# Recurrence and merge of a hybrid decoder layer written as one stage of twelve turns, with fp16 parts in the merge and fill weights split on ScalarE and VectorE

## Chip, core and metric

One NeuronCore of one Trainium2 chip runs the whole layer. The metric is the device time in microseconds (us). A profiled execution gives the span from its first to its last instruction, and a trace of every instruction. Engines: TensorE (PE; PEld is its weight load), VectorE (DVE), ScalarE (ACT), GpSimd (POOL), SyncE (SP), which only starts transfers. Each has its own instruction queue and works it off in order.

## The reference

16 meta tokens are set in front of 1024 tokens of width 1024. One layer follows, then a final norm:

```python
xn = rmsnorm(h, attn_norm_g); proj = xn @ w_in          # q k v iq ik iw | hq hf hi hg | ga gh
att = dsa_attention(...)                                # index scores, top-256 keys, softmax
f = lb + (1 - lb) * sigmoid(hf); kk = 1 - f             # recurrence, 4 heads of 128 x 128
state = exp(b_last) * state + (kk * exp(b_last - b)).T @ v
o = (q * exp(b)) @ state + masked pairs @ v
hgr = rms(o) * hgrn_norm_g * silu(hg)
mix = sigmoid(ga) * (att @ w_up_attn) + sigmoid(gh) * (hgr @ w_up_hgrn)
h = h + mix @ w_out
h = h + moe(rmsnorm(h, ffn_norm_g))                     # router, top 4 of 32 experts
```

## The kernel before

The kernel is a row of stages with a barrier between them; each opens its own buffers and semaphores, and each engine's program is written out by hand. Rows are handled in nine tiles of 128 (`NT`), the merge in the eight that hold real tokens (`OT`).

`stage_project` (0 to 142 us) normalizes the rows, keeps them transposed in fp16 parts (`xnT`) and computes the attention columns of the projection. A product in fp16 parts is three: high x high, high x low part of the weight, low x high (`PARTS_XW`), the weights scaled by 256 (`WS`).

`stage_attention` (142 to 917) works tile i for softmax, tile i + 1 for the selection of keys and tile i + 2 for index scores at once. Between its own products TensorE has a fixed list of fill products (`fill`, `room`, `ends`): the 4096 other columns of the projection in eight groups of 512 (`FCHUNKS`), 68 units in all. Their weights come in halves of four row blocks. A half is loaded and then split into parts by GpSimd alone, in `split_half`: it scales (L557), casts (L560) and subtracts (L562), and then starts the next load. SyncE loads the rows of each tile, and in each of the first eight turns it also stores a block of 600 zero rows (`scratch_y`, L535), needed by the experts.

`stage_hgrn` (917 to 1188) runs the recurrence, one tile a turn, in a hardware loop. TensorE transposes q and f (`turn`), then does the keys, the masked pairs, 16 outer products kst x v (L1277) into four banks, and 32 output products (L1285 and L1287), a block of 32 rows each. VectorE updates the state between them. The result is stored in `scratch_hgr`.

`stage_merge` (1188 to 1507) loads it again with the attention rows and the gates: two branch products (L1448), gating and sum on VectorE, a product with `w_out` (L1463), the residual, the norm, the stored rows in parts, and the router's logits (L1475). The steps are skewed over the loop: branches of tile i, output product of tile i - 1, router of tile i - 2. Its matmul operands are fp32; the trace shows two records for each such product.

`stage_route`, `stage_experts` and `stage_combine` follow.

## Time and profile before

| | |
|---|---|
| runs shown | 2905.76 us median of 3 (2897.53 to 2906.57) |
| profiled execution | 2900.24 us, span 2898.7 us, granted clock 0.902 |
| TensorE busy | 2460.0 us (85%) |
| VectorE, ScalarE, GpSimd busy | 1989.8, 1450.5, 474.6 us |
| project / attention / recurrence / merge | 142 / 775 / 271 / 319 us |
| route, experts and combine | from 1507 to 2899 us |

A share of busy time is an average over stages with different limits, so each stage has to be read by itself. A granted clock of 1.00 is 2.4 GHz on TensorE, 0.50 is 1.2 GHz. A busy TensorE at 0.50 does half of what it could.

### The profile page before, as it was taken

Reading aid. Unit: us, or ns where it says so; the run is one execution under the profiler, and the core shown is the slowest. Engines: PE = TensorE matmul, PEld = TensorE weight load, DVE = VectorE, ACT = ScalarE, POOL = GpSimd, SP = SyncE. Lnnn points to the kernel's source line nnn. Section 1 sums busy time; section 2 is a strip of 40 time slices with the busy share of each in tenths; the row PEclk is TensorE's granted clock in tenths of the full one; section 3 lists DMA queues with packets and bytes.
Section 4 is the critical chain, followed back from the end, with each engine's and each line's share of the span. In section 5 each row is a group of like instructions: output and inputs, shape, how many; then the busy total and the mean of one; then the engine's idle time right before and its main releaser. Section 6 shows DMA issues by size and latency. Waiting matters only on the chain. (4 is left out here: it accounts for less than half of the span.)

```text
span 2898.7 us, 64217 instructions
## 1 busy us (share of the span) xinstructions
PE 2460.0 (85%) x25881; PEld 1926.5 (66%) x25881; DVE 1989.8 (69%) x2687; ACT 1450.5 (50%) x2055; POOL 474.6 (16%) x400
## 2 busy tenths in 40 slices
PE   6829999988986787799973999999999999999940
PEld 5714555544554344344443999999999999999940
DVE  4156899888852554122235888888888999999936
ACT  4012332322223332122213787788888899999831
POOL 0071444321300000000004311111010000000013
PEclk9958999999997775699976999999999999999975
DMA  5291432111002212222117999999999999999947
GB/s 185 81 290 52 122 108 81 55 44 41 33 26 89 64 47 72 104 80 87 65 45 213 338 326 324 327 336 341 352 347 354 362 403 399 400 401 401 394 148 275
DMA packets 171750, 594.97 MB, mean 205 GB/s; under 512 B 20368, under 2 KB 26136, under 8 KB 170584
## 3 DMA queue, kind: packets, MB, share of 16 engines
q1 hardware_dynamic: 139640, 487.90, 46.6%
q0 software_dynamic: 31968, 105.12, 10.7%
q8 instruction: 97, 1.59, 0.2%
q14 instruction: 45, 0.37, 0.0%
HBM read 510.37 MB, written 82.58 MB: 205 GB/s over the span
## 5 line engine op out<-in xcount | busy, mean ns | idle before, releaser
L1953 DVE SCALAR_TENSOR_TENSOR e_w<-e_raw,e_w 128x2048 f16<-128x2048 f32 x384 | 876.2, 2289 | 119.3 <-ACT e_w L1949 114.9
L1949 ACT ACTIVATE e_w<-e_raw 128x2048 f16<-128x2048 f32 x384 | 739.0, 1937 | 148.5 <-PE e_acc L2113 98.3
L2113 PE MATMUL e_acc<-e_xT,e_w 128*128 128x128 f16 (+2 forms) x12288 | 764.4, 224 | 5.7 <-ACT e_yT L2309 2.1
L2113 PEld LDWEIGHTS e_acc<-e_xT,e_w 128*128 128x128 f16 x12288 | 754.4, 98 | 8.0 <-DVE e_w L1953 2.3
L2113 PE MATMUL e_acc<-e_a,e_w 128*128 128x128 f16 (+2 forms) x6144 | 385.6, 225 | 3.7 <-DVE e_a L2209 3.7
L2113 PEld LDWEIGHTS e_acc<-e_a,e_w 128*128 128x128 f16 x6144 | 376.8, 98 | 3.9 <-DVE e_w L1953 3.9
L880 PE MATMUL a_ps_x<-a_fw,xnT 128*128 128x512 f16 x840 | 201.8, 382 | 0.0
L880 PE MATMUL a_ps_l<-a_fw,xnT 128*128 128x512 f16 x792 | 190.2, 383 | 9.6 <-ACT a_fst L773 9.6
L661 DVE MAX8 a_top<-a_score 128x8 f32<-128x272 f32 (+6 forms) x224 | 188.6, 842 | 5.8
L662 DVE MATCH_REPLACE8 a_score<-a_top,a_score 128x272 f32<-128x272 f32 (+6 forms) x224 | 184.9, 826 | 0.0
L880 PEld LDWEIGHTS a_ps_l<-a_fw,xnT 128*128 128x128 f16 x792 | 78.2, 101 | 93.8 <-issue 19.7
L880 PEld LDWEIGHTS a_ps_x<-a_fw,xnT 128*128 128x128 f16 x840 | 83.8, 102 | 82.5 <-issue 4.3
L684 DVE CUSTOM_DVE_ANT_0 a_lg<-a_ps_l,a_drop 128x144 f32<-128x144 f32 (+7 forms) x64 | 49.4, 772 | 128.2 <-PE a_ps_l L843 112.9
L765 ACT COPY a_pT<-a_ps_t 128x512 f32<-128x512 f32 (+3 forms) x112 | 55.4, 494 | 160.1 <-PE a_ps_t L853 160.1
L749 ACT ACTIVATE a_rel<-a_ps_x 128x144 f32<-128x144 f32 (+7 forms) x64 | 42.5, 664 | 181.6 <-PE a_ps_x L831 150.7
L569 POOL DMA_DIRECT2D scratch_proj<-a_fst x68 | 37.1, 546 | 488.3 <-ACT a_fst L773 476.0
L1463 PE MATMUL m_ps_o<-w_out,m_mixT 128*128 128x512 f32 x256 | 114.9, 608 | 2.5 <-ACT m_mixT L1496 2.5
L831 PE MATMUL a_ps_x<-a_ikT,a_iqT 128*128 128x512 f32 (+4 forms) x224 | 86.1, 504 | 32.8 <-ACT a_rel L749 30.8
L2001 POOL DMA_INDIRECT e_xg<-scratch_xn,e_idx x44 | 86.6, 1969 | 165.9 <-DMA e_idx<-scratch_token 161.6
L865 PEld LDWEIGHTS a_ps_o<-a_val,a_pT 128*128 128x128 f32 x704 | 92.1, 200 | 14.9 <-ACT a_pT L765 7.5
L334 PE MATMUL p_acc<-p_wp,xnT 128*128 128x266 f16 x864 | 101.8, 280 | 0.0
L334 PEld LDWEIGHTS p_acc<-p_wp,xnT 128*128 128x128 f16 x864 | 85.3, 99 | 15.4
(292 smaller groups left out, 3094.8 us busy)
## 6 DMA issues: line engine op xcount, KB each, us to landing
e_raw<-in_w_gate SPq DMA_DIRECT2D x128, 1024.0 KB, 8.2
e_raw<-in_w_up SPq DMA_DIRECT2D x128, 1024.0 KB, 7.0
e_raw<-in_w_down SPq DMA_DIRECT2D x128, 1024.0 KB, 7.3
scratch_y<-a_start SPq DMA_DIRECT2D x8, 2400.0 KB, 16.7
scratch_proj<-a_fst POOLq DMA_DIRECT2D x68, 256.0 KB, 2.3
a_fraw<-in_w_in POOLq DMA_DIRECT2D x16, 1024.0 KB, 6.1
m_gate<-scratch_proj SPq DMA_DIRECT2D x8, 1024.0 KB, 4.9
scratch_y<-e_yr POOLq DMA_DIRECT2D x16, 512.0 KB, 7.5
```

What stands on the lines that cost most here:

```text
L334: last = pe.matmul(acc[:, b, 0:CW], xnT[:, xp, k, t * P:(t + 1) * P], wp[:, u % 2, wq, k, :], start=(k == 0 and p == 0), stop=(k == KT - 1 ...
L661: ch.link(dve.max(top8[:, :], s))
L662: ch.link(dve.match_replace(s, top8[:, :], s, TAKEN))
L765: act.copy(pT[:, n % 2, 4 * g:4 * g + k, :], ps_t[:, 0:k * P].rearrange("p (m t) -> p m t", m=k)).then_inc(s_te, 1)
L831: last = pe.matmul(ps_x[:, c // 512, 0:e - c], iqT[:, i % 2, h, :], ikT[:, FRONT + c:FRONT + e], start=True, stop=True)
L865: last = pe.matmul(ps_o[:, h * HD:(h + 1) * HD], pT[:, n % 2, t, :], val[:, t, v:v + HD], start=(t == 0), stop=(t == i))
L880: last = pe.matmul(fill_bank(u), xnT[:, xp, k, t * P:(t + 1) * P], fw[:, c % 2, wq, k, :], start=(k == 0 and p == 0), stop=(k == KT - 1 an ...
L1463: last = pe.matmul(ps_o[:, n, :], mixT[:, k, :], wo[:, k, n * 512:(n + 1) * 512], start=(k == 0), stop=(k == KT - 1))
L1949: act.activation(w[:, n % RING, 0, :, :], raw[:, n % RAW, :, :], ACT.Copy, scale=WS).then_inc(s_hi, 1)
L1953: dve.scalar_tensor_tensor(out=w[:, n % RING, 1, :, :].rearrange("p k f -> p (k f)"), in0=raw[:, n % RAW, :, :].rearrange("p k f -> p (k f ...
L2001: pool.indirect_dma_start(out=xg[0:h, a_, :], out_offset=None, in_=scr["xn"], in_offset=bass.IndirectOffsetOnAxis(ap=idx[0:h, a_:a_ + 1], ...
L2113: last = pe.matmul(bank[:, o:o + cap], w[:, n % RING, wp, k, f * P:(f + 1) * P], x[:, s * KPB + k, xp, 0:cap], start=first, stop=done)
```

## The change

**Fill weights.** GpSimd no longer computes on them. For each half ScalarE writes the high part with its scale in one instruction (`split_hi`), VectorE writes the rest in one (`split_lo`), and GpSimd only starts the next load (`next_half`). The first halves are split between the first tiles' work, the others at the end of the head in which the last unit of a group ended. The eight zero stores go out with the last four row tiles, two each.

**One stage.** `stage_recur` takes the place of `stage_hgrn` and `stage_merge`. It has twelve turns, written out without a loop. In turn t the engines handle tile t's inputs (gates, running sum, scaling), tile t - 1's recurrence, the merge of tile t - 3 (which is the row tile two behind the recurrence's, since the merge has no tile for the front rows) and the norm and router of t - 4. The result of the recurrence stays in SBUF (`res`) and goes to the merge directly. The products with `w_up_attn`, `w_up_hgrn` and `w_out` are in fp16 parts; the sixteen weight row blocks are loaded through a ring of four buffers and split in turns 0, 1 and 2. PSUM: the state's outer products have two banks in place of four, the merge has two for its products and one for its transposes. GpSimd's queue starts the merge's loads and stores.

```diff
-            def split_half(c, half):
-                k = slice(4 * half, 4 * half + 4)
-                raw = fraw[:, half, :, :].rearrange("p k f -> p (k f)")
-                pool.wait_ge(s_fw[half], 16 * (c + 1))
-                pool.tensor_scalar(raw, raw, WS, None, ALU.mult).then_inc(s_fsc, 1)
-                pool.wait_ge(s_fsc, 2 * c + half + 1)
-                hi, lo = (fw[:, c % 2, part, k, :].rearrange("p k f -> p (k f)") for part in range(2))
-                pool.tensor_copy(hi, raw).then_inc(s_fhi, 1)
-                pool.wait_ge(s_fhi, 2 * c + half + 1)
-                pool.tensor_tensor(lo, raw, hi, ALU.subtract).then_inc(s_flo, 1)
-                pool.wait_ge(s_flo, 2 * c + half + 1)
-                load_half(c + 1, half)
+            def next_half(c, half):
+                pool.wait_ge(s_flo, 2 * c + half + 1)
+                load_half(c + 1, half)
...
+        def zeros(i):
+            part, first = NT // 2, NT - NT // 2
+            return range((i - first) * ZERO_DMAS // part, (i + 1 - first) * ZERO_DMAS // part) if i >= first else ()
...
+                if i < EARLY:
+                    next_half(i, 0)
+                    next_half(i, 1)
...
+            def split_lo(c, half):
+                raw, hi, lo = half_of(c, half)
+                dve.wait_ge(s_fhi, 2 * c + half + 1)
+                dve.scalar_tensor_tensor(out=lo, in0=raw, scalar=WS, in1=hi, op0=ALU.mult,
+                                         op1=ALU.subtract).then_inc(s_flo, 1)
             dve.wait_ge(s_tab, 16)
             rope(0)
+            split_lo(0, 0)
+            split_lo(0, 1)
             rope(1)
...
+                    for place in range(3):
+                        for u in ends.get((i, h, place), ()):
+                            for half in range(2):
+                                if u - half in last_of and last_of[u - half] + 2 < FCHUNKS:
+                                    split_lo(last_of[u - half] + 2, half)
...
+            def split_hi(c, half):
+                raw, hi, _ = half_of(c, half)
+                act.wait_ge(s_fw[half], 16 * (c + 1))
+                last = act.activation(hi, raw, ACT.Copy, scale=WS)
+                last.then_inc(s_fhi, 1)
...
-def stage_hgrn(nc, io, scr, ident, wa, wh, wo, s_w):
-def stage_merge(nc, io, scr, ident, wa, wh, wo, s_w, lg):
+def stage_recur(nc, io, scr, ident, lg):
...
+        WROWS, WRING = 2 * KH + KT, 4
+        SPLIT_IN = (range(0, 4), range(4, 10), range(10, 16))
+        TURNS = NT + 3
...
+            def load_w(k):
+                name, r = ("w_up_attn", k) if k < KH else ("w_up_hgrn", k - KH) if k < 2 * KH else ("w_out", k - 2 * KH)
+                if k >= WRING:
+                    sp.wait_ge(s_wlo, k - WRING + 1)
+                sp.dma_start(big[:, k % WRING, :], io[name][0, r * P:(r + 1) * P, :]).then_inc(s_w[k % WRING], 16)
...
+            for t in range(NT):
+                if t + 1 < NT:
+                    load_qf(t + 1)
+                    load_hg(t + 1)
+                if 1 <= t:
+                    load_v(t)
+                if t < 2:
+                    for k in SPLIT_IN[t + 1]:
+                        load_w(k)
...
+            for t in range(2, TURNS):
+                m, x, n = merged(t), normed(t), merged(t + 1)
+                if n is not None:
+                    if n:
+                        pool.wait_ge(s_bt, 2 * n - 1)
+                    pool.dma_start(br[:, :], scr["att"][rows_in(n), :]).then_inc(s_br, 16)
+                    if n:
+                        pool.wait_ge(s_mix, n)
+                    else:
+                        pool.wait_ge(s_wlo, WROWS)
+                    pool.dma_start(gate, scr["proj"][rows_in(n), C_GA:IN_COLS].rearrange("p (g c) -> p g c", g=2)
+                                   ).then_inc(s_gate, 16)
+                if x is not None:
+                    pool.wait_ge(s_xs, x + 1)
+                    pool.dma_start(scr["xn"][rows_of(x), :], xs[:, :, :].rearrange("p c d -> p (c d)")).then_inc(s_xns, 16)
+                if m is not None:
+                    pool.wait_ge(s_h2, m + 1)
+                if n is not None:
+                    pool.dma_start(hin, scr["h"][rows_in(n), :]).then_inc(s_hin, 16)
+                if m is not None:
+                    pool.dma_start(scr["h2"][rows_of(m), :], h2).then_inc(s_h2s, 16)
...
+            def split_lo(k):
+                dve.wait_ge(s_whi, k + 1)
+                dve.scalar_tensor_tensor(out=wsp[:, 1, k, :], in0=big[:, k % WRING, :], scalar=WS, in1=wsp[:, 0, k, :],
+                                         op0=ALU.mult, op1=ALU.subtract).then_inc(s_wlo, 1)
+            def branch_lo(m, j):
+                dve.wait_ge(s_bth, 2 * m + j + 1)
+                dve.tensor_tensor(brT[:, j, 1, :, :], ps_t.rearrange("p (k t) -> p k t", t=P),
+                                  brT[:, j, 0, :, :], ALU.subtract).then_inc(s_btl, 1)
...
+            for t in range(TURNS):
+                i, r, m, x = tile_in(t), recurred(t), merged(t), normed(t)
+                if i is not None:
+                    forget(i)
+                if t < len(SPLIT_IN):
+                    for k in SPLIT_IN[t]:
+                        split_lo(k)
+                if m is not None:
+                    branch_lo(m, 0)
+                if x is not None:
+                    variance(x)
+                if r is not None:
+                    mask(r)
+                if m is not None:
+                    branch_lo(m, 1)
+                if i is not None:
+                    running_sum(i)
+                if m is not None:
+                    gate_attention(m)
+                if r is not None:
+                    states(r, (0, 1))
+                if x is not None:
+                    norm(x)
+                if m is not None:
+                    gate_recurrence(m)
+                if r is not None:
+                    states(r, (2, 3))
+                if x is not None:
+                    bias(x)
+                if m is not None:
+                    mix_lo(m, 0)
+                    mix_lo(m, 1)
+                if r is not None:
+                    normalize(r)
+                if i is not None:
+                    scale(i)
+                if m is not None:
+                    add(m)
...
+            for t in range(TURNS):
+                i, r, m, x = tile_in(t), recurred(t), merged(t), normed(t)
+                if i is not None:
+                    sigmoids(i)
+                if t < len(SPLIT_IN):
+                    for k in SPLIT_IN[t]:
+                        split_hi(k)
+                if m is not None:
+                    branch_hi(m, 0)
+                    gates(m)
+                if x is not None:
+                    squares(x)
+                act.preload_act_table_set("natural_log_exp_and_others")
+                if i is not None:
+                    logs(i)
+                if m is not None:
+                    branch_hi(m, 1)
+                if r is not None:
+                    take_keys(r)
+                if x is not None:
+                    rstd(x)
+                if i is not None:
+                    exps(i)
+                if x is not None:
+                    take_xn(x, 0)
+                    take_xn(x, 1)
+                if m is not None:
+                    mix_hi(m, 0)
+                    mix_hi(m, 1)
+                if r is not None:
+                    statistics(r)
+                if i is not None:
+                    decay(i)
...
+            def branch_product(m, j, done):
+                pe.wait_ge(s_btl, 2 * m + j + 1)
+                if j:
+                    pe.wait_ge(s_ma, m + 1)
+                elif m:
+                    pe.wait_ge(s_h2, m)
+                else:
+                    pe.wait_ge(s_wlo, WROWS)
+                for k in range(KH):
+                    for p, (xp, wq) in enumerate(PARTS_XW):
+                        for n in range(2):
+                            last = pe.matmul(ps_m[:, n, :], brT[:, j, xp, k, :],
+                                             wsp[:, wq, KH * j + k, n * 512:(n + 1) * 512],
+                                             start=(k == 0 and p == 0), stop=(k == KH - 1 and p == 2))
+                last.then_inc(done, 1)
...
+            for t in range(TURNS):
+                i, r, m, x = tile_in(t), recurred(t), merged(t), normed(t)
+                if i is not None:
+                    turn(i)
+                if m is not None:
+                    turn_attention(m)
+                if r is not None:
+                    pairs(r)
+                if m is not None:
+                    turn_recurrence(m)
+                if r is not None:
+                    turn_keys(r)
+                if m is not None:
+                    branch_product(m, 0, s_ua)
+                if r is not None:
+                    outer(r, 0)
+                    outer(r, 1)
+                    outputs(r, 0)
+                    outer(r, 2)
+                    outputs(r, 1)
+                if m is not None:
+                    branch_product(m, 1, s_ub)
+                if x is not None:
+                    turn_xn(x, 0)
+                    turn_xn(x, 1)
+                    route(x)
+                if r is not None:
+                    outer(r, 3)
+                    outputs(r, 2)
+                    outputs(r, 3)
+                if m is not None:
+                    turn_mix(m, 0)
+                    turn_mix(m, 1)
+                    out_product(m, range(KT)).then_inc(s_op, 1)
```

TensorE in a full turn. Before, from the recurrence loop and, behind the "...", from the merge loop (`g_ps_s` is the outer product, `g_ps_o` the output, `m_ps_u` the branches, `m_ps_o` the projection, x the count):

```order
L1277 MATMUL g_ps_s<-g_v,g_kst 128x128 x16
L1285 MATMUL g_ps_o<-g_state,g_qs 32x128
L1287 MATMUL g_ps_o<-g_v,g_at 32x128
...
L1448 MATMUL m_ps_u<-w_up_attn,m_brT 128x512 x8
L1448 MATMUL m_ps_u<-w_up_hgrn,m_brT 128x512 x8
L1433 MATMUL m_ps_t<-ident,m_mix 128x128 x8
L1463 MATMUL m_ps_o<-w_out,m_mixT 128x512 x8
L1433 MATMUL m_ps_t<-ident,m_xn 128x128 x8
L1475 MATMUL m_ps_t<-m_wr,m_xT 128x32 x8
```

After, in one turn of `stage_recur`; `m_w` are the weights' parts, and the pair L1575, L1577 stands four times for each block of 32 rows:

```order
L1609 MATMUL m_ps_m<-m_w,m_brT 128x512 x24
L1562 MATMUL g_ps_s<-g_v,g_kst 128x128 x8
L1575 MATMUL g_ps_o<-g_state,g_qs 32x128
L1577 MATMUL g_ps_o<-g_v,g_at 32x128
...
L1609 MATMUL m_ps_m<-m_w,m_brT 128x512 x24
L1582 MATMUL m_ps_t<-ident,m_xn 128x128 x8
L1645 MATMUL m_ps_t<-m_wr,m_xT 128x32 x8
L1562 MATMUL g_ps_s<-g_v,g_kst 128x128 x4
L1575 MATMUL g_ps_o<-g_state,g_qs 32x128
L1577 MATMUL g_ps_o<-g_v,g_at 32x128
...
L1582 MATMUL m_ps_t<-ident,m_mix 128x128 x8
L1629 MATMUL m_ps_m<-m_w,m_mixT 128x512 x48
```

The outer products and outputs of two blocks now stand between the attention branch (first x24) and the recurrence branch (second x24), the other two behind the router; the projection (x48) ends the turn. Each product of a branch has become three (before, the projection's x8 stands twice, with a wait between).

GpSimd at the start of attention before: behind tile 1's copies a half of the fill weights by three instructions, then the next load (the other half follows in the same way):

```order
L588 COPY a_val<-a_rows 128x128
L594 COPY a_ik<-a_rows 128x128
L596 COPY a_qpair<-a_rows 128x4x64 x2
L557 TENSOR_SCALAR a_fraw<-a_fraw 128x2048
L560 CAST a_fw<-a_fraw 128x2048
L562 TENSOR_TENSOR a_fw<-a_fraw,a_fw 128x2048
L549 DMA a_fraw<-in_w_in 128x4x512
```

VectorE at the same place after: the halves of group 0 (first x2) and of group 1 (second x2), behind the rope of tile 0 and behind the index scores and the mask of tile 1:

```order
L637 TENSOR_SCALAR a_iws<-a_rows 128x8
L702 SCALAR_TENSOR_TENSOR a_fw<-a_fraw,a_fw 128x2048 x2
L629 TENSOR_TENSOR a_t<-a_rows,a_tab 128x80
...
L648 SCALAR_TENSOR_TENSOR a_score<-a_rel,a_iws,a_score 128x144 x7
L674 TENSOR_SCALAR a_drop<-a_score 128x144
L702 SCALAR_TENSOR_TENSOR a_fw<-a_fraw,a_fw 128x2048 x2
L648 SCALAR_TENSOR_TENSOR a_score<-a_rel,a_iws,a_start 128x272
```

The splits have moved from a queue beside the tiles' work into VectorE's own queue (and ScalarE's), ahead of the rope of tile 1 and ahead of the index additions of tile 2.

## Rows read from the trace of the kernel before

**Rows 1.** Windows over four stretches: start:end, length, busy and count per engine, clock, DMA.
```profile
142.00:229.00 87.00, 23.64 (x59) 13.60 (x60) 49.63 (x84) 14.55 (x43) 60.50 (x39) 0.50 0.83 264
229.00:917.00 688.00, 624.04 (x3146) 361.15 (x3144) 524.35 (x987) 200.58 (x401) 190.62 (x134) 0.98 0.19 58
917.00:1188.00 271.00, 198.12 (x1261) 106.87 (x1261) 128.64 (x323) 78.15 (x190) 3.01 (x9) 0.63 0.23 76
1188.00:1507.00 319.00, 288.42 (x832) 143.84 (x832) 66.82 (x72) 72.94 (x103) 12.27 (x23) 0.89 0.23 81
```

**Rows 2.** Timeline of 142 to 232 us: start, duration, engine, line, operation [idle before].
```profile
148.87 1.11 SPq L535 DMA_DIRECT2D scratch_y<-a_start  x1
...
157.95 0.27 ACT L742 COPY a_ikT<-a_ps_t 128x128 f32<-128x128 f32 x1
...
186.72 8.00 DVE L650 SCALAR_TENSOR_TENSOR a_score<-a_rel,a_iws,a_score 128x144 f32<-128x144 f32 x5
...
196.07 0.45 PE L818 MATMUL a_ps_t<-ident,a_rows 128*128 128x128 f32 x1
...
229.71 2.77 PE L880 MATMUL a_ps_l<-a_fw,xnT 128*128 128x512 f16 x6
```

**Rows 3.** Timeline of GpSimd, 369 to 381 us: one half of fill weights.
```profile
369.37 5.39 POOL L557 TENSOR_SCALAR a_fraw<-a_fraw 128x2048 f32<-128x2048 f32 x1
374.82 1.89 POOL L560 CAST a_fw<-a_fraw 128x2048 f16<-128x2048 f32 x1
376.79 4.08 POOL L562 TENSOR_TENSOR a_fw<-a_fraw,a_fw 128x2048 f16<-128x2048 f32 x1
```

**Rows 4.** Groups of the page: busy us, mean ns; the experts' weight splits, 2048 columns.
```profile
L1953 DVE SCALAR_TENSOR_TENSOR e_w<-e_raw,e_w 128x2048 f16<-128x2048 f32 x384 | 876.2, 2289 | 119.3 <-ACT e_w L1949 114.9
L1949 ACT ACTIVATE e_w<-e_raw 128x2048 f16<-128x2048 f32 x384 | 739.0, 1937 | 148.5 <-PE e_acc L2113 98.3
```

**Rows 5.** VectorE groups by shape, 236 to 917 us: the index additions over 1040 columns.
```profile
L650 DVE SCALAR_TENSOR_TENSOR a_score<-a_rel,a_iws,a_score 128x1040 f32<-128x1040 f32 x7 | 11.4, 1635 | 0.2
...
L650 DVE SCALAR_TENSOR_TENSOR a_score<-a_rel,a_iws,a_start 128x1040 f32<-128x1040 f32 x1 | 1.3, 1302 | 0.0
```

**Rows 6.** Timeline of TensorE in the recurrence: a turn's start, outer products, outputs of two turns.
```profile
983.27 0.45 PE L1253 MATMUL g_ps_f<-ident,g_qf 128*128 128x128 f32 x1 [6.05 <-issue]
...
1017.72 2.93 PE L1277 MATMUL g_ps_s<-g_v,g_kst 32*128 32x128 f32 x32
...
1022.25 0.64 PE L1285 MATMUL g_ps_o<-g_state,g_qs 128*32 128x128 f32 x2
1022.82 0.63 PE L1287 MATMUL g_ps_o<-g_v,g_at 32*32 32x128 f32 x2
...
1051.15 0.41 PE L1285 MATMUL g_ps_o<-g_state,g_qs 128*32 128x128 f32 x2
1051.48 0.40 PE L1287 MATMUL g_ps_o<-g_v,g_at 32*32 32x128 f32 x2
```

**Rows 7.** Windows in two turns of the recurrence and behind one tile of the merge.
```profile
1048.50:1062.00 13.50, 13.38 (x96) 6.84 (x95) 7.85 (x22) 3.41 (x7) 0.00 (x0) 0.99 0.12 39
1021.50:1038.30 16.80, 16.59 (x60) 5.20 (x58) 4.70 (x17) 2.36 (x5) 0.00 (x0) 0.50 0.00 0
1320.00:1324.00 4.00, 3.27 (x24) 2.51 (x23) 1.22 (x1) 2.57 (x4) 0.70 (x2) 1.00 0.00 0
1325.50:1331.50 6.00, 5.30 (x8) 2.19 (x7) 3.21 (x3) 4.36 (x5) 0.00 (x0) 0.50 0.85 277
```

**Rows 8.** Timeline of TensorE in the merge, 1289 to 1306 us: eight fp32 products.
```profile
1298.79 7.03 PE L1448 MATMUL m_ps_u<-w_up_hgrn,m_brT 128*128 128x512 f32 x16
```

**Rows 9.** Timeline of TensorE in attention, 299 to 316 us: nine fill products.
```profile
311.94 2.10 PE L880 MATMUL a_ps_x<-a_fw,xnT 128*128 128x512 f16 x9
```

**Rows 10.** Timeline of the recurrence, 1015 to 1017 us: ScalarE and VectorE at a turn's start.
```profile
1015.68 0.60 ACT L1190 ACTIVATE g_sg<-g_ps_f 128x512 f32<-128x512 f32 x1 [4.62 <-PE g_ps_q L1254]
1016.31 1.12 DVE L1099 TENSOR_SCALAR g_f<-g_sg,g_lbt 128x128 f32<-128x128 f32 x4 [2.11 <-ACT g_sg L1190]
```

624 lines of the change are left out of this document (287 added, 337 removed).

## Prediction

> **What bounds the kernel now.** I read the busy times of the stages first, then the clock and the TensorE rows inside them, then what the other engines do at the places that the change touches. In the four stretches of [rows 1] the reader is to see three different limits. From 142 to 229 us TensorE is busy 24 of 87 us while GpSimd is busy 61 and VectorE 50: the attention stage is waiting to start. From 229 to 917 TensorE is busy 624 of 688 us at a granted clock of 0.98: this part is bound by the product stream, with VectorE (524) close behind. From 917 to 1507 the recurrence (271 us) and the merge (319 us) follow each other. TensorE is busy 198 and 288 us in them, so 73 and 31 us of it are idle, and the clock is 0.63 and 0.89. In the recurrence "busy" hides half the loss: the same pair of output products starts 0.33 us apart in one turn and 0.57 us apart in another [rows 6], and the clock of those stretches is 0.99 and 0.50 (2.4 and 1.2 GHz) [rows 7]. The experts and the last stage, 1507 to the end, aren't touched.
>
> **Part 1: the start of attention.** Before, eight zero stores of 2.4 MB go out among the first row loads (the first at 148.87), and GpSimd splits fill weights at 5.39 + 1.89 + 4.08 = 11.4 us a half [rows 3], four halves here; VectorE's small additions, over 144 columns, stand still meanwhile (five in 8.00 us) [rows 2]. Keys of tile 2 are turned at 196.07 and the first fill product comes at 229.71 [rows 2]. Now the zeros go out with tiles 5 to 8, and each half is one ScalarE and one VectorE instruction, 1.94 and 2.29 us [rows 4]. They stand in the chain: after the first keys, copied by 158.2 [rows 2], ScalarE's two take until 162, VectorE's until 164.8, rope of tile 1 until 166.7. The eight index heads of tile 1, without the blocks, end near 183 instead of 196; then the next two halves (ScalarE to 187, VectorE to 189.5) come ahead of GpSimd's copies for tile 2, because GpSimd waits for them before it issues the next load. So keys 2 turn at about 192 (-4), and eight heads follow without blocks, at an estimated 1.8 us each and 8 for the turns and the first logits behind them: first fill at 215 in place of 229.7. Term: **-14 us**, between -8 (copies later) and -20.
>
> **Part 2: the middle of attention.** Twelve more halves. VectorE gets 12 x 2.29 = 27 us and ScalarE 12 x 1.94 = 23 us in their streams; GpSimd's 12 x 11.4 = 136 us go. What VectorE gets back: the addition over 1040 columns takes 1635 ns on average and 1302 when free [rows 5]; if all 48 of its kind carry that 0.33 us it is 16 us. Net +11 us on VectorE, and where it meets the end of a head it can wait for ScalarE's half too (1.94 each, 23 in all). TensorE has 64 us of idle time in these 688 [rows 1], and its stream is fixed, so part is hidden. I take **+8 us**; -5 if all is hidden and the blocks were on the path, +25 if VectorE's net and over half of ScalarE's lie open.
>
> **Part 3: one turn of the new stage.** One tile of recurrence plus one of merge costs now 271/9 + 319/8 = 70 us. In the new order TensorE decides the turn; its pieces, at the high clock unless said:
> (a) 20 transposes and 16 pair products up to the key turn. The product after them can't begin before the VectorE remainder of the attention rows is taken: turn 0.9, sigmoids 0.6 + 0.6, copy 0.6 and meanwhile forget (1.1 + 0.4 + 0.7), remainder 0.7, with about 0.8 of handing over; then 8 transposes. [rows 10] has two of these. 6.2 us.
> (b) attention branch: 24 fp16 products. Nine fp16 products take 2.10 us in the fill [rows 9], 0.215 us each, and 0.43 at 1.2 GHz. 5.2 us at the high clock. [...] I take 7.0.
> (c) outer products 0, 1, 2 and outputs 0, 1. Sixteen outer products 2.93 us [rows 6], so 12 are 2.2; sixteen output products are 5.4 at 0.33 and 9.0 at 0.565. In the turn at 1051 the outputs kept the high clock once they had it [rows 6, 7], and (b) hands it to them: 7.6.
> (d) recurrence branch: 5.2 if the clock is kept, 7.3 if not.
> (e) the xn turn, its two copies and the router: 0.43 twice, copies with handing over 1.0 twice, router 2.0: 4.9.
> (f) outer 3 and outputs 2, 3: 0.7 + 5.4 = 6.1 high, 10.0 low. Before (f) is a stretch of little work, like the one behind which the merge lost its clock; I put two in three on low.
> (g) turn of the mix through one bank, with a ScalarE copy and a VectorE remainder between its halves: 2.7.
> (h) output projection: 48 fp16 products, 10.4 high, 12.5 with a low start.
> High throughout from (c): 6.2 + 7.0 + 7.6 + 5.2 + 4.9 + 6.1 + 2.7 + 10.4 = 50. Clock lost in (e): 56. Lost in (c) too: 61. I take **55** a turn. The fp16 parts themselves save little: a tile of merge takes 32 fp32 products, 7.03 us for eight [rows 8] (two records each), 28 us; 96 x 0.215 = 20.7. VectorE's list in a turn comes to 27 us and ScalarE's to 16, so they cover themselves unless a wait is in the wrong place; normalize and scale (about 10 us after the last output) lie under (h).
>
> **Part 4: the turns at the ends.** Three turns run before the merge starts. The fourth turn of the recurrence began at 983.27 [rows 6], 66 after 917. Sixteen weight rows of 1024 are now split between (half of [rows 4] each: 1.0 and 1.2 us, 1.28 with its start), four, six and six a turn, ahead of the running sum on VectorE, and rows go through a ring of four, so the load waits for the split: 6.8, 9.7 and 12 us, 28 together. The outputs of the second and third turn, which ran high before, stand behind a long idle time and run low: 2 x 7.3. Keys are copied behind the logs: 4. So 113 in place of 66. Then one turn without the normalization part (50), five full (275), one without a recurrence input (54), one with merge only (33), one with router only (12), 1.5 to leave: 113 + 50 + 275 + 54 + 33 + 12 + 1.5 = 538.5, against 590. Term: **-51.5 us**; a microsecond on a turn counts seven times. At 61 a turn it is -9.5, at 48 it is -100.
>
> **Sum.** -14 + 8 - 51.5 = -57.5 us. The profiled execution took 2900.24 us (span 2898.7), so 2843; it lies 5.5 below the median of the runs shown, 2905.76, and on that footing the forecast is 2905.8 - 57.5 = **2848 us**.
>
> **Rivals.**
> 1. The clock is lost in every low stretch, (c) as well: 61 a turn, 2890 us. For it: the turn at 1022, where outputs ran at 0.50 for 16.8 us [rows 6, 7]. Against: there the fp32 32-row outer products stood alone before the outputs, for 2.9 us; now they stand in twos after 24 dense products. Chance 0.19.
> 2. The clock doesn't come back even for the branch products, because each burst is short. Then (a) is 7, (b) and (d) 10.3 each, (c) 12, (e) 6.5, (f) 10, (g) 3.3, (h) 20.5: 80 a turn, -51.5 + 7 x 25 = +123, 3023 us. It decides from 63 a turn on, where the gain of the whole change is gone. Against: in the merge the clock came back within 6 us [rows 7], and 24 products at 0.43 last 10. Chance 0.05. The Trainium skill, in "TensorE: Matmul & The Clock Gate" (HAM oscillation), describes this: bursts with gaps between them are started at the reduced clock again and again. [...]
> 3. The splits stall attention: at each of 12 halves the head waits for ScalarE's and VectorE's (4.2) and 2 more for the order, without cover: 75 - 16 = +59 in Part 2 in place of 8. With 55 a turn that is 2899, no change that could be told; with 61 it is 2941, slower. For it: VectorE is busy 524 of 688 us. Against: TensorE's idle time there is only 64 us, so its stream isn't strictly tied to VectorE. Chance 0.12, half of it slower.
> 4. The merge's parts don't overlap at all, so that only fp16 counts: 8 x 6.9 = -55 less two more low starts a tile of 2.1 us, 8 x 4.2 = 34: -21, and the splits of 28 take it back: about 2905, no change. Chance 0.04.
> The forecast itself (48 to 58 a turn) has 0.60.
>
> **How the numbers follow.** The forecast's own range: turns of 48 to 58 give -100 to -30, attention -20 to +10: 2795 to 2880. To hold 8 in 10 it takes in most of rival 1: **2795 to 2897**. A measurement of this kernel tells 0.3%, 9 us, from no change. Faster by more: the forecast, nearly all of rival 1: 0.80. Within: what is left of rival 1, half of rival 3 and rival 4, 0.08. Slower: rival 2, half of rival 3 and what I haven't seen: 0.12.
>
> **What would show it.** First fill at about 215 (it was 229.7), and attention ending at 905 to 920. Full turns, read from the first q transpose of one to that of the next, of 50 to 58 us; granted clock of the stage 0.75 to 0.9. Outputs 0 and 1 at 0.33 us each, outputs 2 and 3 often at 0.565. The last fp16 product of the projection ends each turn, and the next turn's first transpose follows it at once. The prediction is wrong if VectorE or ScalarE ends the turn instead, if the clock is 0.5 in the branch products, or if attention is longer than before.

## The result, and the profile after

The changed kernel takes 2879.34 us (median of six runs, 2871.31 to 2884.45) against 2901.65 us (2891.05 to 2909.88) of the kernel before, run beside it: the ratio is 0.9922, 95% interval 0.9897 to 0.9947, so it is 22 us faster, where 57.5 were forecast. The sign held, and so did the range, which was drawn to take in most of rival 1; the size was out by a factor of two and a half. The end of attention came 4 us earlier than forecast, which is luck and hides that much of a miss of 36 us in the joint stage. The two profiled executions differ by 25.4 us (span 2898.7 and 2873.3), and all the sums below are made between these two.

First the stretches that answer to [rows 1]. In the changed kernel they are: start of attention, attention, the first three turns of the joint stage (until the first tile of the merge enters), and the rest of that stage. Columns: start:end, length, busy and count of TensorE, its weight loads, VectorE, ScalarE, GpSimd, then granted clock, DMA share, GB/s.

```profile
142.00:212.70 70.70, 24.47 (x60) 13.75 (x61) 27.07 (x88) 22.44 (x48) 14.35 (x27) 0.50 0.43 151
212.70:907.90 695.20, 625.40 (x3145) 360.50 (x3143) 532.52 (x998) 221.08 (x412) 51.06 (x99) 0.98 0.25 75
907.90:1025.10 117.20, 60.78 (x289) 32.95 (x290) 55.48 (x108) 41.41 (x70) 4.04 (x11) 0.51 0.37 129
1025.10:1482.00 456.90, 405.59 (x2060) 208.60 (x2060) 179.27 (x337) 110.96 (x229) 20.28 (x38) 0.78 0.18 59
```

Attention went as forecast. The first fill product, at 229.71 before [rows 2], stands at 212.72, and the last VectorE operation of attention ends 9.9 us earlier than before (902.74 for 912.6):

```profile
212.72 1.49 PE L906 MATMUL a_ps_l<-a_fw,xnT 128*128 128x512 f16 x3
...
902.74 0.69 DVE L694 TENSOR_TENSOR a_att<-a_ps_o,a_rinv 128x512 f32<-128x512 f32 x1
```

So the start brought 17 us (forecast 14) and the middle gave 7 back (forecast 8), read from one execution of each kernel. The joint stage, from GpSimd's first memset at 907.87 to the first routing operation at 1481.90, takes 574.0 us where recurrence and merge took 589.7: it brings 15.7 us where 51.5 were forecast. All of the miss lies there. The last of the four rows shows the kind of loss: TensorE is busy 406 of 457 us, but at a granted clock of 0.78.

One full turn (turn 5; turns are counted from 0, full ones are 4 to 8) on TensorE. The first and last line are the first transpose of this turn and of the next:

```profile
1131.42 0.27 PE L1531 MATMUL g_ps_fk<-ident,g_qf 128*128 128x128 f32 x1
...
1132.82 0.90 PE L1542 MATMUL g_ps_o<-g_qe,g_ke 128*32 128x32 f32 x32
1135.96 1.12 PE L1582 MATMUL m_ps_t<-ident,g_res 128*128 128x128 f32 x4 [2.24 <-DVE m_brT L1302]
...
1137.73 6.11 PE L1609 MATMUL m_ps_m<-m_w,m_brT 128*128 128x512 f16 x24
1143.77 1.71 PE L1562 MATMUL g_ps_s<-g_v,g_kst 32*128 32x128 f32 x16
1145.40 0.41 PE L1575 MATMUL g_ps_o<-g_state,g_qs 128*32 128x128 f32 x2
...
1152.31 0.64 PE L1575 MATMUL g_ps_o<-g_state,g_qs 128*32 128x128 f32 x2
...
1153.43 6.77 PE L1609 MATMUL m_ps_m<-m_w,m_brT 128*128 128x512 f16 x24
...
1162.65 1.97 PE L1645 MATMUL m_ps_t<-m_wr,m_xT 128*128 128x32 f32 x16 [0.68 <-ACT m_xT L1461]
1164.55 1.15 PE L1562 MATMUL g_ps_s<-g_v,g_kst 32*128 32x128 f32 x8
...
1172.83 0.64 PE L1575 MATMUL g_ps_o<-g_state,g_qs 128*32 128x128 f32 x2
...
1176.48 1.11 PE L1582 MATMUL m_ps_t<-ident,m_mix 128*128 128x128 f32 x4 [1.41 <-DVE m_mixT L1320]
1177.39 11.93 PE L1629 MATMUL m_ps_m<-m_w,m_mixT 128*128 128x512 f16 x48
1189.16 0.27 PE L1531 MATMUL g_ps_fk<-ident,g_qf 128*128 128x128 f32 x1
```

The order of work and the waits are those that the prediction named: 2.2 us for the attention remainder, 0.7 twice in the router part, 1.4 between the halves of the mix, the projection last and the next turn right behind it. What differs is speed. The same output product lasts 0.41 us at 1145.40 and 0.64 at 1152.31, with nothing but output products between them. The clock of the same turn (columns: TensorE busy and count, clock, DMA):

```profile
1137.70:1143.80 6.10, 6.10 (x27) 0.87 0.32 126
1143.80:1149.50 5.70, 5.70 (x44) 1.00 0.00 1
1149.50:1156.00 6.50, 6.50 (x22) 0.50 0.01 3
1156.50:1166.50 10.00, 8.65 (x56) 1.00 0.23 50
1166.60:1180.00 13.40, 11.99 (x42) 0.50 0.27 97
1180.50:1189.20 8.70, 8.70 (x42) 1.00 0.01 2
```

The two long falls of this turn come within output products that follow each other without a gap, and the clock comes back only in the dense fp16 products behind them. The stretch from 1149.50 shows TensorE busy 6.50 of 6.50 us, at 1.2 GHz. Two things in other turns go with it. In turns 5 to 8 there is also a short low stretch at the passage from (a) to (b), behind the wait of 2.2 us (first window below, turn 5). And in turns 6 and 7 the second long fall comes before the outputs, in the router part, behind its two waits of 0.7 us (second and third window, turn 6); these are the turns of 61 us. In turn 3, which has no router part, outer 3 and outputs 2 and 3 stand right behind the branch products and stay at 2.4 GHz (last window):

```profile
1136.00:1139.20 3.20, 3.20 (x12) 0.50 0.95 369
1214.50:1221.00 6.50, 5.15 (x30) 1.00 0.00 0
1221.50:1241.50 20.00, 18.59 (x67) 0.50 0.31 93
1050.60:1088.00 37.40, 33.66 (x218) 1.00 0.28 92
```

The way out of the stage (1481.90 - 1475.24 = 6.7 us; it was 2.0 behind the merge before):

```profile
1475.05 0.19 DVE L1353 TENSOR_TENSOR logits<-m_ps_t,m_rb 128x32 f32<-128x32 f32 x1 [5.24 <-PE m_ps_t L1645]
1481.87 0.16 POOL L1759 MEMSET r_zero<- 128x75 int32 x1 [11.22 <-POOLq L118]
1481.90 0.85 DVE L1778 MAX8 r_top<-logits 128x8 f32<-128x32 f32 x8 [6.66 <-PEq L118]
```

L118 is the function that clears a stage's semaphores, on GpSimd; the merge stage before wasn't followed by it.

### The profile page after: what moved, and what is told of

Same layout as the page of the kernel before. It is cut to its first block and busy times, and to the rows that moved or that the text cites. A ratio compares the mean times of both kernels' runs of the same rounds, so it can differ in the third digit from the quotient of the medians.

```text
span 2873.3 us, 64272 instructions
## 1 busy us (share of the span) xinstructions
PE 2441.0 (85%) x26137; PEld 1916.3 (67%) x26137; DVE 2014.5 (70%) x2751; ACT 1480.3 (52%) x2077; POOL 296.8 (10%) x368
## 3 DMA queue, kind: packets, MB, share of 16 engines
q0 software_dynamic: 33760, 115.60, 11.9%
## 5 line engine op out<-in xcount | busy, mean ns | idle before, releaser
L1609 PE MATMUL m_ps_m<-m_w,m_brT 128*128 128x512 f16 x384 | 101.4, 428 | 1.5 <-DVE m_big L1308 1.5
L1629 PE MATMUL m_ps_m<-m_w,m_mixT 128*128 128x512 f16 x384 | 95.8, 415 | 0.0
## 6 DMA issues: line engine op xcount, KB each, us to landing
scratch_y<-a_start SPq DMA_DIRECT2D x8, 2400.0 KB, 21.5
```

Of the source, the lines that this page charges most:

```text
L1609: last = pe.matmul(ps_m[:, n, :], brT[:, j, xp, k, :], wsp[:, wq, KH * j + k, n * 512:(n + 1) * 512], start=(k == 0 and p == 0), stop=(k = ...
L1629: last = pe.matmul(ps_m[:, n, :], mixT[:, xp, k, :], wsp[:, wq, 2 * KH + k, n * 512:(n + 1) * 512], start=(k == 0 and p == 0), stop=(k == ...
```

## The experiments

Theory A: the forecast gain went to the clock, in the output products and the thin work around them. Rivals: B, the costs of the fp16 parts (splits ahead, remainders on the path); C, the fp16 parts bring nothing at the clock that is granted; and for the clock itself, that only waits take it, or that it falls whatever stands there. "Turn" below is the mean of turns 4 to 7, "stage" runs from GpSimd's first memset to the first routing operation. Both come from the profiled execution. The joint stage begins at 904 to 912 us in executions of the same attention code, so the stage's length tells more than the total.

| kernel | us (before beside it) | ratio to before, 95% | stage | turn |
|---|---|---|---|---|
| changed | 2879.3 (2901.7) | 0.9922 [0.9897, 0.9947] | 574.0 | 59.3 |
| attention only | 2884.2 (2899.6) | 0.9939 [0.9915, 0.9964] | 586.6 | none |
| joint stage only | 2888.8 (2899.6) | 0.9951 [0.9931, 0.9971] | 572.4 | 59.7 |
| fp32 merge | 2877.7 (2899.6) | 0.9908 [0.9880, 0.9936] | 578.3 | 62.0 |
| waits filled | 2854.0 (2899.6) | 0.9830 [0.9801, 0.9859] | 552.7 | 55.8 |
| outputs 0, 1 interleaved | 2851.3 (2901.3) | 0.9838 [0.9812, 0.9863] | 552.8 | 56.3 |
| all outputs interleaved | 2847.7 (2901.3) | 0.9808 [0.9787, 0.9828] | 546.3 | 54.5 |
| splits moved | 2860.4 (2901.3) | 0.9854 [0.9830, 0.9878] | 564.7 | 59.7 |
| not cleared | 2873.6 (2901.3) | 0.9906 [0.9881, 0.9932] | 569.6 | 59.7 |
| outputs 2, 3 filled by one | 2893.8 (2903.6) | 0.9962 [0.9943, 0.9981] | 591.4 | 61.4 |
| three edits, no work added | 2824.0 (2903.6) | 0.9729 [0.9703, 0.9754] | 523.5 | 54.5 |
| the same, waits filled | 2804.4 (2903.6) | 0.9652 [0.9627, 0.9677] | 505.3 | 51.1 |
| the same, (a) filled too | 2798.2 (2903.6) | 0.9636 [0.9612, 0.9660] | 498.7 | 49.85 |
| waits and outputs filled | 2882.0 (2899.3) | 0.9912 [0.9874, 0.9950] | 576.7 | 58.5 |
| the same, three a head | 2878.6 (2899.4) | one execution each | 584.6 | 61.0 |
| outputs 2, 3 filled by three | 2886.6 (2899.4) | one execution each | 588.0 | 61.0 |

### The two halves of the change

> The kernel before, with the changed attention stage alone (fill weights split by ScalarE and VectorE, zero stores later); recurrence and merge stay two stages. All theories of the new stage say the same here: the profile puts the last VectorE operation of attention 9.9 us earlier, so the ratio to the kernel before should be 0.9965 (-10 us, between -5 and -14). If it is nearer to zero, part of the gain came from what the new stage does with the end of attention, and the stage's own share is larger than the 15.7 us that I read.

> The changed kernel with the attention stage of before: only the new joint stage. If the two parts of the change add up, -16 us against before (ratio 0.9946, between -10 and -20). Full turns should read 57 to 60 us as in the changed kernel, since nothing in them depends on attention; another value would mean that what stands ahead of the stage sets its clock.

Measured: attention alone is 18 us faster (10 to 25), the stage alone 14 (8 to 20). The stage's interval holds the 16 expected. That of attention begins just above the 10 expected and overlaps the upper part of its range (5 to 14). The sum, 32, is above the whole (22, interval 15 to 30), but not by more than the intervals allow. With the old attention ahead of it the stage is 572.4 us long against 574.0, so it doesn't depend on what stands ahead.

### The merge in fp32

```diff
-        wsp = sb("m_w", [P, 2, WROWS, D], F16)
+        wsp = sb("m_w", [P, WROWS, D])
...
-                    for p, (xp, wq) in enumerate(PARTS_XW):
-                        for n in range(2):
-                            last = pe.matmul(ps_m[:, n, :], mixT[:, xp, k, :],
+                    for n in range(2):
+                        last = pe.matmul(ps_m[:, n, :], mixT[:, k, :],
...
```

> The changed kernel with the merge's products in fp32: weights loaded straight in, no splits in the first three turns, no remainders of the branches and the mix. Theory A (the gain was lost to the clock of each turn): the fp32 products cost 28 us a tile in place of 20.7 at the high clock, +59 over eight tiles, less 28 for the splits and 1.4 a turn for the remainders on the path (11): +10 to +25 against the changed kernel, with full turns of 62 to 66. Theory B (fixed costs: the splits ahead and the handings-over of the parts ate the gain): the first three turns shorter by 28 or more and full turns no longer than 60, so 20 to 35 us faster than the changed kernel. Theory C (the fp16 parts bring nothing at the clock that is granted): full turns within 1 us of 59.

Measured: the first three turns take 91.3 us (909.2 to 1000.5) in place of 117.2, 26 shorter (I had put the splits at 28), and a turn 62.0 in place of 59.3. Over the turns with a merge tile the parts give back what the splits cost: the total is the same as the changed kernel's within the intervals (2877.7 and 2879.3). None of the theories stands as written. A has its turns of 62, but not its +10 to +25: (a) and (g) are together 2.9 us shorter without the remainders, where 1.4 a turn was expected, and the clock is a little higher (0.81 against 0.77 over turns 4 to 7), the attention branch at 2.4 GHz in every turn (7.0 us, against 5.3 to 7.0 in fp16). B has its 26 us ahead, but not its short turns; C is refuted by 2.7 us a turn. Taken together, the fp16 parts brought about nothing in this kernel.

### The waits filled

```diff
                 if x is not None:
                     turn_xn(x, 0)
+                    if r is not None:
+                        warm(4)
                     turn_xn(x, 1)
+                    if r is not None:
+                        warm(4)
                     route(x)
...
                     turn_mix(m, 0)
+                    if r is not None:
+                        warm(5)
                     turn_mix(m, 1)
```

`warm(n)` issues n fp16 products of 512 columns into `ps_fk`; nobody reads the result.

> The changed kernel with additional fp16 products of 512 columns into a bank that is free at that time, whose result nobody reads: four in each of the two waits of the normalization part (e), five in the wait between the halves of the mix (g), in turns with a recurrence tile. Theory A, with (e) as the place where the clock goes: outputs 2 and 3 at 0.33 us each (5.8 us with outer 3 in place of 9.4), projection 10.4 to 10.8 in place of 11.6, full turns 54 to 55, 20 to 30 us faster than the changed kernel. If the clock is not what costs: the additional products stand in waits and change nothing, 0 to +5 us. If they take longer than the waits they fill: up to 13 x 0.43 = 5.6 a turn, +30.

Measured: 25 us faster than the changed kernel though 13 products a turn are added, the stage 21 us shorter, turns 55.8. The size is theory A's, the place isn't: outputs 2 and 3 still take 8.4 us (5.3 at the high clock), since the clock falls about 1 us behind their start. Two windows of turn 6, one on either side of the fall:

```profile
1211.00:1220.00 9.00, 9.00 (x57) 1.00 0.16 24
1221.00:1231.00 10.00, 10.00 (x36) 0.50 0.39 136
```

TensorE has no idle time in these 19 us, and the clock falls all the same. So waits aren't needed for the fall, though filling them ended the falls in the router part. Most of the gain lies behind: the products in (g) bring the clock back before the projection, which takes 10.4 us in every turn in place of 11.5 to 12.6, and the clock is carried into the attention branch (5.3 in three of the four turns, 6.2 on average in the changed kernel).

### Real work between the outputs

A "head" is one pair of output products, L1575 and L1577, for one of the four heads. The first variant issues the recurrence branch's 24 products among outputs 0 and 1, the second among all four outputs:

```diff
+                dense = branch_product(m, 1, s_ub) if m is not None else iter(())
...
-                    outputs(r, 0)
+                    outputs(r, 0, dense, 3)
                     outer(r, 2)
-                    outputs(r, 1)
+                    outputs(r, 1, dense, 3)
```

`outputs(i, j, dense, n)` takes the next n products behind each head's pair of output products.

> The changed kernel with the same operations, TensorE's order alone changed: the recurrence branch's 24 fp16 products no longer stand behind outputs 1 but among outputs 0 and 1, three behind each pair of output products. Theory A (the clock falls in the long rows of output products themselves, 32 columns of weights at a time, and not only in waits): (c)+(d) together 16.3 us in the changed kernel become 14 (3.3 + 10.7 / 2 + 5.2), the clock stays high there, full turns 57 instead of 59.3, 10 to 15 us faster than the changed kernel. Theory B (the clock falls after a fixed time whatever TensorE does, or because of what stands ahead): (c)+(d) stay at 16 or more and the kernel within 3 us of the changed one.

The second variant:

```diff
+                    outputs(r, 0, dense, 2)
                     outer(r, 2)
+                    outputs(r, 1, dense, 2)
+                    outer(r, 3)
+                    outputs(r, 2, dense, 1)
+                    outputs(r, 3, dense, 1)
```

> The changed kernel with all four outputs among the recurrence branch's products (outer 3 brought forward; two products behind each pair in outputs 0 and 1, one in outputs 2 and 3), and VectorE's last two state steps ahead of the gate of the recurrence. Theory A: (c), (d) and (f), 25.7 us a turn now, become 19 to 20, full turns 52 to 54, so 35 to 50 us faster than the changed kernel. If only the waits of (e) and (g) took the clock: (f) is gone from behind (e), so 3 us a turn come back, 20 us. If VectorE's later gate of the recurrence holds up the mix turn: turns of 58 or more, nothing gained.

Here VectorE's last two state steps also move, ahead of its gate of the recurrence.

Measured: 2851.3 us for the first, 28 faster than the changed kernel (10 to 15 were expected), by a new order of the same instructions alone; 21 us of it lie in the stage. Three products and one head of outputs 0 in turn 5 (timeline), and two windows of the same turn, with the interleaved stretch and with the low one behind it:

```profile
1144.71 0.82 PE L1611 MATMUL m_ps_m<-m_w,m_brT 128*128 128x512 f16 x3
1145.46 0.41 PE L1575 MATMUL g_ps_o<-g_state,g_qs 128*32 128x128 f32 x2
1145.80 0.40 PE L1577 MATMUL g_ps_o<-g_v,g_at 32*32 32x128 f32 x2
```

```profile
1136.50:1160.50 24.00, 22.65 (x133) 1.00 0.09 17
1161.00:1177.00 16.00, 14.59 (x50) 0.50 0.26 93
```

(c) and (d) together take 14.0 us in every full turn, in place of 16.9 on average, and the clock is high for 24 us on end; it then falls in outer 3 (as here) or within 1 us of outputs 2, which still stand alone. With all four interleaved every output product of the full turns lasts 0.41 us, and (c), (d) and (f) together take 21.3 us in place of 27.0 (19 to 20 expected). Turn 5, the interleaved stretch and the low one behind it:

```profile
1141.00:1171.50 30.50, 28.77 (x166) 1.00 0.08 16
1171.70:1178.30 6.60, 5.32 (x15) 0.50 0.55 205
```

Turns are 54.5 (expected 52 to 54), and 32 us are gained (expected 35 to 50): what is left of the low clock now lies in (e), (g), the start of (h) and the end of (a) with (b), where the waits are. That is theory A for the outputs, against the rival that only waits take the clock (3 us a turn; 4.8 were measured), and against the one that it falls some time after it rose, whatever stands there.

### The splits moved, the semaphores not cleared

```diff
-        SPLIT_IN = (range(0, 4), range(4, 10), range(10, 16))
+        SPLIT_IN = (range(0, 0), range(0, 8), range(8, 16))
...
                 if r is not None:
                     states(r, (2, 3))
+                if t < len(SPLIT_IN):
+                    for k in SPLIT_IN[t]:
+                        split_lo(k)
```

and the same on ScalarE behind `exps(i)`.

> The changed kernel with the weight splits of the first three turns moved: eight in each of turns 1 and 2, behind the state steps on VectorE and the exponentials on ScalarE, where both engines wait for outputs 2 and 3; the rows are loaded by GpSimd's queue. If the splits are what makes the first three turns long (the fp32 variant had them 26 us shorter): three turns 22 to 28 us shorter, same full turns, 20 to 28 us faster than the changed kernel. If the split's place does not matter, because the loads through the ring of four are late: under 8 us.

```diff
-        clear(nc, stage_recur(nc, io, scr, ident, lg))
+        stage_recur(nc, io, scr, ident, lg, ctx)
```

> The changed kernel with the joint stage's semaphores kept to the end of the kernel instead of cleared behind it by GpSimd. If the clearing is what makes the way out of the stage 6.7 us instead of 2.0: last bias addition to first routing operation 2 us, the stage 4 to 5 us shorter in the profile (too little for the ratio to tell). If it is the last store of xn that is waited for: unchanged.

In the changed kernel TensorE waits in turn 1 for the turned keys, whose copy stands on ScalarE behind six splits and the logs, of which two wait for rows to land:

```profile
941.26 1.06 ACT L1413 ACTIVATE m_w<-m_big 128x1024 f16<-128x1024 f32 x1 [2.65 <-DMA m_big<-in_w_out]
...
946.75 0.57 ACT L1429 COPY g_kst<-g_ps_fk 128x512 f32<-128x512 f32 x1
...
947.46 1.83 PE L1562 MATMUL g_ps_s<-g_v,g_kst 32*128 32x128 f32 x9 [11.45 <-ACT g_kst L1429]
```

With the splits moved that wait is 1.67 us:

```profile
936.62 1.91 PE L1559 MATMUL g_ps_s<-g_v,g_kst 32*128 32x128 f32 x16 [1.67 <-ACT g_kst L1426]
```

and the first three turns take 98.5 us in place of 117.2, 18.7 shorter; the rest of the 26 comes back as an end of each of turns 1 and 2 that is 3.8 us longer. Turn 3 is 5.8 us longer (54.6 for 48.8, at a lower clock), so the stage of the profiled execution, the slowest of four, gains 9, and the medians differ by 19 (expected 20 to 28). What the edit is worth shows better below: together with the semaphores not cleared it makes the stage of the fully interleaved kernel 22.8 us shorter (546.3 to 523.5). Without the clearing the way out, from the end of the bias addition at 1471.65 to 1473.26, is 1.6 us, and the stage 4.3 shorter, as expected:

```profile
1471.46 0.19 DVE L1351 TENSOR_TENSOR logits<-m_ps_t,m_rb 128x32 f32<-128x32 f32 x1 [5.24 <-PE m_ps_t L1643]
1473.26 0.84 DVE L1775 MAX8 r_top<-logits 128x8 f32<-128x32 f32 x8 [1.60 <-PEq L960]
```

### One product behind each head

> The changed kernel with one additional fp16 product of 512 columns (result read by nobody) behind each head's output products in outputs 2 and 3 of the full turns, nothing moved. Theory A (the output products alone don't keep the clock, whatever the waits before them do): the eight heads take 5.3 + 8 x 0.215 = 7.0 us in place of 8.3 to 9.0, full turns 1 to 3 us shorter although work is added, 7 to 15 us faster than the changed kernel. If the clock fell for another reason, the heads stay at 9.0 and get 3.4 added at the low clock: 12.4, 20 us slower.

```diff
                     last = pe.matmul(ps_o[r, c], at[r, h, :], v[r, c], start=False, stop=True)
+                    for _ in range(pad):
+                        pe.matmul(ps_fk, wsp[:, 0, 0, 0:P], wsp[:, 0, 0, 0:512], start=True, stop=True)
```

My theory, as it stood, fell here. The kernel is 14 us slower than the changed one, turns 61.4: the clock falls behind the first head of outputs 2 and the products are added at the low clock, 12.5 us for the eight heads as the other reading said. Turn 6, timeline and windows:

```profile
1233.44 0.40 PE L1579 MATMUL g_ps_fk<-m_w 128*128 128x512 f16 x1
1233.77 0.64 PE L1575 MATMUL g_ps_o<-g_state,g_qs 128*32 128x128 f32 x2
```

```profile
1223.50:1233.50 10.00, 8.65 (x55) 1.00 0.22 43
1234.50:1250.50 16.00, 14.59 (x46) 0.50 0.19 69
```

So filling the waits moves the fall but doesn't stop it, and one product a head doesn't stop it either. Both together, and then three a head with and without the waits filled (these two for the clock, one execution each):

```diff
-                    outputs(r, 2, 0 if x is None else 1)
-                    outputs(r, 3, 0 if x is None else 1)
+                    outputs(r, 2, 0 if x is None else 3)
+                    outputs(r, 3, 0 if x is None else 3)
```

> The changed kernel in its own order, with both fillings that were tried singly: additional fp16 products in the waits of (e) and (g), and one behind each head of outputs 2 and 3. With the waits alone the clock fell in the middle of outputs 2 and 3; with the outputs alone it fell in their first head. Theory D (what counts is the stretch of thin work as a whole, waits, 32-column router products and output products together, not one of them): with both, outputs 2 and 3 with their additional products take 7.0 us, router and projection are at the high clock, turns 54 to 55, about 2850 us, which is like the waits alone (8 x 0.215 = 1.7 us are added and 3.1 given back). Theory E (the clock falls some time after it rose, whatever stands there): the fall stays in outputs 2 and 3, turns 57 or more, 2865 us or more.

> The kernel of the run before with three additional products behind each head of outputs 2 and 3 instead of one, the ratio at which the interleaved outputs 0 and 1 kept the clock; waits of (e) and (g) filled as well. For the clock, not for the time (5.2 us of work are added a turn). Theory F (the ratio of dense to thin products decides): the heads at 0.67 us in every full turn, outputs 2 and 3 at 5.3 + 5.2 = 10.5 us, clock high through (f) in all turns, turns 57 to 58. Theory G (the order decided, not the ratio: outputs that stand behind the router part lose the clock): heads at 1.1 us in most turns as with one product, turns 64.

> The same three products behind each head of outputs 2 and 3, the waits of (e) and (g) not filled. Theory F with the outputs alone deciding: high through (f), heads at 0.67 us. If the waits of (e) count as well: the clock falls in the first heads, as with one product, and comes back inside (f) because of the dense products there.

Measured: with both, the heads of outputs 2 and 3 last 0.67 us in turn 4 throughout, and in turns 5 to 8 the clock falls after one or two of the eight heads; turns 58.5. D fails. E's numbers come true (57 or more, 2865 or more) and the fall stays in outputs 2 and 3 in four of five turns, but its reason doesn't fit the interleaved kernels, where the clock stays high for 24 and 31 us on end. With three a head (2878.6 and 2886.6 us, 2899.4 before, turns 61.0 in both) the clock falls behind the output products of the first head, the second head runs low, and from the third on the clock is back and stays to the end of the turn. Turn 6 with the waits filled:

```profile
1229.50:1232.00 2.50, 2.50 (x8) 0.50 0.97 367
1233.00:1260.00 27.00, 24.43 (x156) 0.99 0.19 56
```

In turns 4 to 8 the filled waits made no difference to that. So the density of the stream counts: with three products a head the outputs keep the clock, with one they mostly don't. Why it still falls at the first head isn't shown; I take it that what stands ahead, outputs 0 and 1, (d) and (e), which these kernels leave as they were, counts too. F is right in its cause and wrong in that it would reach back to the first heads; G is refuted, since the outputs stand behind the router part here too and keep the clock from their third head on.

### The parts together

The first kernel is the changed one with all outputs interleaved, the splits moved and the semaphores not cleared. The second adds the products in the waits of (e) and (g), the third these too:

```diff
                     pairs(r)
                 if m is not None:
+                    if r is not None:
+                        warm(8, ps_s[:, 0, :])
```

> Three of the edits together, no work added: all outputs among the recurrence branch's products, splits moved behind the state steps, semaphores not cleared. If the parts are independent: 32 + 18 + 5 us faster than the changed kernel, about 2825 us (2815 to 2835), full turns 54.5. If the splits' gain had come through the clock of the turns behind them, it vanishes here: 2840.

> The same three edits plus the additional fp16 products in the waits of (e) and (g). Theory A: with the outputs dense and the waits filled the clock stays high from the attention branch to the end of the turn, so projection 10.4 and router part high: full turns 50 to 51.5, 25 us faster than without the additional products, about 2800 us. If another engine becomes the bound once TensorE keeps its clock (VectorE has 27 us of work in a turn, but its normalization and scaling, 10 us, must end under the projection): turns stay at 53 or more, the next turn's pair products waiting for the scaled keys.

> As the one before, and eight more additional products behind the pair products, in the 2.2 us for which TensorE waits for VectorE's remainder of the attention rows in (a). Theory A: attention branch at 5.3 in place of 6 to 7 us, turns 0.5 to 1.5 us shorter than without them, 3 to 10 us in all. If the wait was at the high clock anyway: within 3 us of the one before.

Measured: 2824.0, 2804.4 and 2798.2 us, all near what was expected (2815 to 2835; about 2800; 3 to 10 less). The last differs from the one before it by less than the intervals tell, but its profile is plain: the clock isn't lost at all in turns 4 to 8, and each takes 49.85 us.

```profile
1103.97:1153.80 49.83, 48.71 (x298) 24.86 (x297) 25.05 (x48) 15.01 (x32) 2.74 (x5) 1.00 0.25 80
```

VectorE and ScalarE do the same 25.05 and 15.0 us of work in a turn as in the changed kernel; neither became the bound. 49.85 is the forecast's own turn with the clock high from (c) on (50). This kernel adds 21 products a turn that nobody reads; the one without any (2824.0) is a plain reordering, 55 us faster than the changed kernel and 2.7% faster than the one before.

## Why the prediction was wrong in its size

**What bounds the kernel, Parts 1 and 2** held. First fill 212.7 (forecast 215), end of attention 902.7 + 0.7 (forecast 905 to 920, just outside on the early side); the stage begins 10.1 us earlier, forecast 6, and 6 to 14 in the other executions of the same attention code.

**Part 3 failed in (c)**, at this step: "the outputs kept the high clock once they had it, and (b) hands it to them: 7.6". (b) does hand it over, but the outputs lose it. Forecast and measured, mean of the five full turns, in us:

| piece | forecast, high / low | measured |
|---|---|---|
| (a) turns, pairs, wait | 6.2 | 5.8 |
| (b) attention branch | 7.0 | 6.2 |
| (c) outer 0 to 2, outputs 0, 1 | 7.6 | 10.2 (9.2 to 11.4) |
| (d) recurrence branch | 5.2 / 7.3 | 6.6 |
| (e) router part | 4.9 | 4.8 |
| (f) outer 3, outputs 2, 3 | 6.1 / 10.0 | 10.2 |
| (g) mix turn | 2.7 | 3.4 |
| (h) projection | 10.4 / 12.5 | 11.9 |

The sum is 59.3 with the rounding, where I took 55. The work and its waits are in place; the difference is clock, and with the clock held (the last kernel above, same work and more) the sum is 49.85. Against my case with the clock lost in (e) alone, 56, the step costs 2.6 in (c) and 1.4 in (d), which then starts low. I had read the turn at 1051 [rows 6, 7], where outputs ran high for 13.5 us, as a state that outputs keep. The trace of the kernel before doesn't bear that out: of its nine turns, the outputs ran high in four (the 1st, 2nd, 5th and 6th) and almost wholly low in five, some 11 us against 17 to 18, all without idle time. The 1st, 4th and 8th:

```profile
943.10:953.90 10.80, 10.75 (x65) 1.00 0.26 99
1020.70:1038.00 17.30, 17.30 (x64) 0.52 0.00 1
1131.50:1149.40 17.90, 17.90 (x64) 0.50 0.00 0
```

So the rows spoke for either outcome, and I gave the low one to a rival. What decides between the two for the same products isn't shown by any run here. Five full turns at +4.3 are 21.5 us.

No run shows the 7.0 of (b) as such: it was high throughout in turn 4 (5.3) and low at its start in the others (6.0 to 7.0), 6.2 on average. And rows 7, which rival 2 reads as the clock coming back within 6 us, show only its low stretch; the trace has the clock at 0.50 until 1331.5 and at 1.00 from 1332.1 on, in the branch products.

**Part 4** was out by less. First three turns 117.2 (forecast 113): the splits cost 26 of it, forecast 28. Turn 3 48.8 (50), turn 9 56.9 (54), turn 10 35.0 (33), turn 11 12.9 (12). To leave 6.7 (1.5): this is the clearing of the semaphores, which the change adds behind this stage and I hadn't counted; without it the way out is 1.6. Together: 4.2 - 1.2 + 21.5 + 2.9 + 2.0 + 0.9 + 5.2 = 35.5, which is 574.0 - 538.5.

**The fp16 parts**: I had them at 7 us a tile. The comparison with fp32 gives 2.7 a turn, and they cost 26 ahead of the merge.

**The rivals.** Rival 1 (61 a turn, 2890, chance 0.19) is what happened, in cause and nearly in size: two of the five full turns are 60.9 and 61.1, the mean is 59.3. It deserved at least the weight of the forecast. Rival 2 (clock never back): no, dense products brought it back every time. Rival 3 (attention stalls): no, attention gained. Rival 4 (no overlap): no.

The Trainium skill, in "TensorE: Matmul & The Clock Gate" (HAM oscillation), ties this loss to waits for transfers between bursts of products, and advises a loop order in which TensorE doesn't wait, or larger products. The trace agrees that waits count, though those of a turn here, 0.7 to 2.2 us, are shorter than the page's: with the one in (g) filled the projection takes 10.4 us, and with the one in (a) filled too the clock isn't lost there. In (c) and (f) the measurement differs: the clock fell in stretches without any idle time, and there mixing in dense products held it.

## What to carry to other kernels

Judge a TensorE stream by the granted clock of each stretch, not by its busy share: short fp32 products with 32 rows or 32 columns of the array can fill every microsecond and still lose the clock. When such products and wide ones stand in one program and don't depend on each other, interleave them; the order alone was worth 28 to 32 us here. When stages are joined, count also what leaves the joint stage and what one-time preparation stands ahead of it.

## What I had not expected of the hardware

- The clock fell to 1.2 GHz with TensorE busy 9.00 of 9.00 us before and 10.00 of 10.00 behind the fall, on fp32 products of 128*32 and 32*32. With two or one fp16 product of 512 columns behind each pair, after a dense start, it was held over the same output products; with one behind each pair of outputs 2 and 3, after a thin start, it was lost in nine of ten full turns. The same products without any filling kept the clock in four of nine turns of the kernel before and in outputs 2 and 3 of turn 3 of the changed one. Which of their properties matters (32 rows or columns, 128 columns moving, fp32) wasn't separated, and what exactly decides isn't settled by these runs.
- fp32 products of 512 columns, though slower in sum (128.1 us for the 128 of the two branches, two records each, against 101.4 us for 384 in fp16), left the total of the kernel unchanged.
- Additional work shortened the kernel: 13 products a turn that nobody reads brought 25 us, and 21 a turn on top of the new order another 26.
